# Weight tiles in DRAM as two blocks of 2 KB rows, on eight cores

## The chip, the cores and the metric

The kernel runs on one Trainium2 chip, on all eight NeuronCores at once, each with its own copy of the inputs. A time is the device time of the slowest core in microseconds. An execution shown with its profile also has a span, from the first to the last instruction of its slowest core.

## The reference

It is one layer of a hybrid encoder for 512 positions of width 2048, in float32. Three groups of attention heads work side by side on one input projection, and a gated MLP with a causal convolution of width 3 follows:

```
h = rms_norm(x, norm1_g)
proj = h @ w_in                      # 2048 x 4424, split into q, k, v of the groups a, b, c and the indexer
oa = diff_attention(...)             # 4 heads, chunk-causal, two softmaxes per head
ob = sliding_window_attention(...)   # 8 heads, window of two chunks, learned sinks
oc = dsa_attention(...)              # 4 heads over the 128 keys that an indexer chooses
x = x + concat(oa, ob, oc) @ w_out   # 2048 x 2048
h = rms_norm(x, norm2_g)
g, u = split(h @ w_up)               # 2048 x 2 * 5632
x = x + (gelu(causal_dwconv(g)) * u) @ w_down   # 5632 x 2048
```

## The kernel before, in words

Each core computes 64 of the 512 positions, and two more ahead of them for the convolution. Keys and values of the 512 positions it computes itself, so every core reads all weights: 368 tiles, each of two k blocks of 128 rows and 512 columns, 512 KB in float32. Only the eight tiles of the block "ckv" are narrower (328 columns).

The tiles are used in one order, `IN_ORDER` and what follows: 72 of w_in, 32 of w_out (`OUT_AT`), 176 of w_up (`UP_AT`), 88 of w_down (`DOWN_AT`); each index `i` has its place in SBUF, `slot_of[i]`, worked out ahead. A place that was used before is free again when TensorE has done the tile in it, which it tells by `pair_done`; as the attention ends, more of SBUF becomes room for tiles (`more_slots`).

All weight tiles are loaded by one queue, SP's, in the order of use. `load_tile(i)` waits for the place (`wait_of[i]`), then issues one transfer (L586) that adds 16 to the semaphore of the place. The last tile alone is two transfers, one for each k block (L590), so that its first half can be used while the second is on its way. Between the first tiles the same queue loads x (L593 to L600), and at the end it stores the result (L612).

In the stages of w_in and w_out ScalarE (L731) and VectorE (L942) split each tile into a high and a low part, and TensorE multiplies three products of the parts (L1137 to L1139). In the stages of w_up and w_down TensorE multiplies the tile as it lies (L1216, L1152). Everything is in one program written out step by step (`program_steps`): beside the matmuls of each tile stand the small steps of attention, convolution and folding.

A tile lies in SBUF as 128 partitions of two k blocks of 512 columns, 4,096 bytes in a row. In DRAM it lies just so: the host orders each weight with `tiles(w)`, which gives (tile, 128, 2, columns), so that one partition's 4,096 bytes are in a row there too.

Of the kernel before, what the change touches and what calls it, by code (L numbers as in the profile page):

```python
# [59 lines left out]
W_IN_BLOCKS = [  # L60
    ("ckv", [(3584, 128), (4352, 72), (3712, 128)], (0, 1, 2, 3)),
    ("iq", [(3840, 512)], None),
    ("ak", [(512, 512)], (0, 1, 2, 3)),
    ("aq", [(0, 512)], None),
    ("av", [(1024, 512)], (0, 1, 2, 3)),
    ("cq", [(3072, 512)], None),
    ("bkv", [(2560, 512)], (2, 3)),
    ("bq0", [(1536, 512)], None),
    ("bq1", [(2048, 512)], None),
]  # L70
BLOCK = {name: b for b, (name, _, _) in enumerate(W_IN_BLOCKS)}
# [20 lines left out]
IN_TILES = PAIRS * len(W_IN_BLOCKS)  # L92
# [16 lines left out]
TILES = DOWN_AT + COLS * DOWN_PAIRS  # L109
# [21 lines left out]
def width(i):  # L131
    return sum(n for _, n in W_IN_BLOCKS[IN_ORDER[i][0]][1]) if i < IN_TILES else BLK
# [139 lines left out]
def trunk_kernel(nc, xT, xq, w_ckv, w_in, w_out, w_up, w_down, par_in, conv_in, lam_in, sinks_in, far_in, rel_bias, one_hot,  # L272
# [16 lines left out]
    for b in EVAC_ORDER:  # L289
        tiles = W_IN_BLOCKS[b][2]  # L290
# [21 lines left out]
    def tensor(name, shape, dt, offset):  # L312
        return nc.alloc_sbuf_tensor_at(name, [P, *shape], dt, offset=offset)
# [135 lines left out]
    slot_of, use_of, wait_of, used = [], [], [], {}  # L449
# [9 lines left out]
    w_raw = {a: tensor(f"w_raw{n}", [2, BLK], F32, a) for n, a in enumerate(used)}  # L459
# [6 lines left out]
    def sem(name):  # L466
        return nc.alloc_semaphore(name)
# [3 lines left out]
    x_second_in, last_half_in = sem("x_second_in"), sem("last_half_in")  # L471
    raw_in = {a: sem(f"raw_in{n}") for n, a in enumerate(used)}
# [97 lines left out]
    @block.sync  # L570
    def _(sp):
        def load_tile(i):
            if wait_of[i]:

                sp.wait_ge(pair_done, wait_of[i])
            if i < IN_TILES:
                b, j = IN_ORDER[i]
                src = w_in[(b - 1) * PAIRS + j] if b else w_ckv[j]
            elif i < UP_AT:
                src = w_out[i - OUT_AT]  # L580
            elif i < DOWN_AT:
                src = w_up[i - UP_AT]
            else:
                src = w_down[i - DOWN_AT]
            if i < TILES - 1:
                sp.dma_start(w_raw[slot_of[i]][:, :, 0:width(i)], src).then_inc(raw_in[slot_of[i]], 16)  # L586
            else:

                for k in range(2):
                    sp.dma_start(w_raw[slot_of[i]][:, k, :], src[:, k, :]).then_inc(last_half_in if k else raw_in[slot_of[i]], 16)  # L590


        sp.dma_start(x_raw[:, :, 0, :], xT[0, :, :, 0, :]).then_inc(x_in[0], 16)  # L593
        sp.dma_start(par[:], par_in).then_inc(par_loaded, 16)
        load_tile(0)
        sp.dma_start(x_raw[:, :, 1, :], xT[0, :, :, 1, :]).then_inc(x_second_in, 16)
        for i in range(1, TILE_NO["iq", PAIRS - 1] + 1):
            b, j = IN_ORDER[i]
            if b == BLOCK["ckv"]:
                sp.dma_start(x_raw[:, :, 2 * j:2 * j + 2, :], xT[j]).then_inc(x_in[j], 16)  # L600
            load_tile(i)
            if i == TILE_NO["iq", 0]:
                sp.dma_start(lam_rows[:], lam_in).then_inc(lam_loaded, 16)
                sp.dma_start(sinks[:], sinks_in).then_inc(lam_loaded, 16)
        sp.dma_start(kmask_ac[0:ROWS, :], mask_ac).then_inc(masks_loaded, 16)
        sp.dma_start(flag[0:ROWS, :], row_flag).then_inc(masks_loaded, 16)
        sp.dma_start(far_bias[:], far_in).then_inc(masks_loaded, 16)
        for i in range(TILE_NO["iq", PAIRS - 1] + 1, TILES):
            load_tile(i)
        for n, (_, cols) in enumerate(OUT_PARTS):  # L610
            sp.wait_ge(out_ready, n + 1)
            sp.dma_start(out[:, cols], resid[0:OWN, cols]).then_inc(stored, 16)  # L612
        sp.wait_ge(stored, 16 * len(OUT_PARTS))
# [855 lines left out]
```

## Time and profile before

| what | us |
|---|---|
| median of 3 runs | 684.61 (683.63 to 684.83) |
| the profiled execution, its own time | 687.76 |
| its span (core 0, the slowest) | 685.9 |
| spans of cores 1 to 7 | 680.7, 678.4, 683.5, 678.7, 682.6, 682.5, 678.8 |
| TensorE busy on core 0 | 636.1, 93% of the span |
| VectorE, ScalarE, GpSimd busy | 232.7, 221.4, 58.2 |
| moved by DMA | 198.49 MB in 60667 packets, mean 289 GB/s |

Times within the trace are counted from the first instruction of the core that is looked at. The granted clock is TensorE's share of its full speed, 0.995 to 1.000 on all cores here. A DMA share is the busy time of the core's 16 DMA engines over a stretch, where 1.00 is all of them busy all the time; a packet that waits for its data counts as busy. A share slightly over 1.00 comes from packets that begin in a stretch and end behind it.

### The profile page before, as it was taken

Reading aid. Unit: us, or ns where it says so; the run is one execution under the profiler, and the core shown is the slowest. Engines: PE = TensorE matmul, PEld = TensorE weight load, DVE = VectorE, ACT = ScalarE, POOL = GpSimd, SP = SyncE. Lnnn points to the kernel's source line nnn. Section 1 sums busy time; section 2 is a strip of 40 time slices with the busy share of each in tenths; the row PEclk is TensorE's granted clock in tenths of the full one; section 3 lists DMA queues with packets and bytes.
Section 4 is the critical chain, followed back from the end, with each engine's and each line's share of the span. In section 5 each row is a group of like instructions: output and inputs, shape, how many; then the busy total and the mean of one; then the engine's idle time right before and its main releaser. Section 6 shows DMA issues by size and latency. Waiting matters only on the chain.

```text
span 685.9 us, 7058 instructions; the slowest of 8 cores (678.4 to 685.9 us)
## 1 busy us (share of the span) xinstructions
PE 636.1 (93%) x2660; PEld 319.5 (47%) x2660; DVE 232.7 (34%) x418; ACT 221.4 (32%) x381; POOL 58.2 (8%) x73
## 2 busy tenths in 40 slices
PE   5999999999997999999999999999999998676776
PEld 4778878886854666663333333333333332111111
DVE  3665347876478768770111001110111010000000
ACT  5866235237376778851111101110111010000000
POOL 2010000300364431000000000000000000000000
PEclk9999999999999999999999999999999999999999
DMA  7999522266996899999999999999999999999994
GB/s 229 300 311 340 199 93 92 77 223 215 321 315 189 258 294 333 317 346 331 323 345 332 325 344 321 337 340 320 336 337 329 333 330 327 337 335 321 347 312 161
DMA packets 60667, 198.49 MB, mean 289 GB/s; under 512 B 6950, under 2 KB 13878, under 8 KB 60568
## 3 DMA queue, kind: packets, MB, share of 16 engines
q1 hardware_dynamic: 60042, 196.47, 86.7%
q0 software_dynamic: 592, 1.58, 1.3%
q8 instruction: 21, 0.34, 0.2%
q14 instruction: 12, 0.10, 0.1%
HBM read 197.46 MB, written 0.57 MB: 289 GB/s over the span
## 4 chain that ended last, share of the span: by engine, by line
PE 70%; DMA 19%; DVE 5%; SPq 2%; ACT 2%; issue 1%; ACTq 0%; DVEq 0%
PE bank L1216 22%; DMA w_raw<-in_w_down 17%; PE bank L1152 13%; PE bank L1137 9%; PE bank L1138 9%; PE bank L1139 9%; DVE w_lo L942 3%; DMA x_raw<-in_xT 2%; SPq L586 2%; PE bank L1378 1%; ACT w_hi L731 1%; PE bank L1352 1%; PE bank L1239 1%; PE bank L1334 1%; DVE soft L1039 1%
## 5 line engine op out<-in xcount | busy, mean ns | idle before, releaser
L1216 PE MATMUL bank<-w_raw,x2T 128*66 128x512 f32 x352 | 155.4, 594 | 0.0
L942 DVE TENSOR_TENSOR w_lo<-w_raw,w_hi 128x1024 fp32r<-128x1024 f32 (+1 forms) x104 | 123.9, 1204 | 58.1 <-ACT w_hi L731 57.9
L731 ACT ACTIVATE w_hi<-w_raw 128x1024 fp32r<-128x1024 f32 (+1 forms) x104 | 106.2, 1031 | 52.7 <-PE bank L1139 49.2
L1152 PE MATMUL bank<-w_raw,gated 128*64 128x512 f32 x352 | 92.4, 621 | 31.0 <-DMA w_raw<-in_w_down 29.3
L1137 PE MATMUL bank<-w_hi,acts_hi 128*128 128x512 f32 (+2 forms) x304 | 119.6, 393 | 1.1 <-DVE w_lo L942 1.1
L1138 PE MATMUL bank<-w_lo,acts_hi 128*128 128x512 f32 (+2 forms) x304 | 115.8, 381 | 0.0
L1139 PE MATMUL bank<-w_hi,acts_lo 128*128 128x512 f32 (+2 forms) x304 | 115.4, 380 | 0.0
L1216 PEld LDWEIGHTS bank<-w_raw,x2T 128*66 128x66 f32 x352 | 47.3, 138 | 97.4 <-issue 97.2
L1152 PE MATMUL bank<-w_raw,x2T 128*64 128x512 f32 x352 | 80.4, 598 | 0.0
L1108 DVE SCALAR_TENSOR_TENSOR conv<-bank,conv_par,conv 128x64 f32<-128x64 f32 x88 | 18.9, 278 | 159.1 <-ACT conv L891 158.7
L1152 PEld LDWEIGHTS bank<-w_raw,gated 128*64 128x64 f32 x352 | 20.1, 137 | 102.0 <-DMA w_raw<-in_w_down 80.0
L1137 PEld LDWEIGHTS bank<-w_hi,acts_hi 128*128 128x128 f32 (+1 forms) x304 | 54.0, 178 | 21.7 <-issue 6.2
L1139 PEld LDWEIGHTS bank<-w_hi,acts_lo 128*128 128x128 f32 (+1 forms) x304 | 53.7, 177 | 14.9 <-issue 0.6
L1138 PEld LDWEIGHTS bank<-w_lo,acts_hi 128*128 128x128 f32 (+1 forms) x304 | 54.1, 178 | 13.1 <-issue 1.3
L731 ACT ACTIVATE g_nat<-bank,rstd2g 66x512 f32<-66x512 f32 x11 | 7.5, 685 | 153.7 <-PE bank L1216 153.7
L1152 PEld LDWEIGHTS bank<-w_raw,x2T 128*64 128x64 f32 x352 | 23.3, 136 | 47.4 <-issue 46.6
L1124 DVE TENSOR_TENSOR resid<-bank,resid 64x512 f32<-64x512 f32 (+1 forms) x5 | 2.9, 577 | 124.0 <-PE bank L1384 124.0
L731 ACT ACTIVATE d_nat<-bank 128x512 f32<-128x512 f32 (+1 forms) x5 | 2.5, 511 | 124.7 <-PE bank L1152 124.7
L1137 PE MATMUL bank<-w_hi,oT_hi 128*66 128x512 f32 x64 | 26.4, 413 | 0.0
L1138 PE MATMUL bank<-w_lo,oT_hi 128*66 128x512 f32 x64 | 25.2, 393 | 0.0
L1139 PE MATMUL bank<-w_hi,oT_lo 128*66 128x512 f32 x64 | 25.2, 393 | 0.0
L1120 DVE TENSOR_TENSOR gated<-bank,gelu_g 128x256 f32<-128x256 f32 x11 | 4.7, 425 | 53.2 <-PE bank L1378 53.2
(172 smaller groups left out, 434.4 us busy)
## 6 DMA issues: line engine op xcount, KB each, us to landing
w_raw<-in_w_up SPq DMA_DIRECT2D x176, 512.0 KB, 18.8
w_raw<-in_w_down SPq DMA_DIRECT2D x87, 512.0 KB, 19.3
w_raw<-in_w_in SPq DMA_DIRECT2D x64, 512.0 KB, 11.8
w_raw<-in_w_out SPq DMA_DIRECT2D x32, 512.0 KB, 8.1
x_raw<-in_xT SPq DMA_DIRECT2D x7, 512.0 KB, 11.4
w_raw<-in_w_ckv SPq DMA_DIRECT2D x8, 328.0 KB, 11.6
resid<-in_xq POOLq DMA_DIRECT2D x1, 528.0 KB, 9.7
x_raw<-in_xT SPq DMA_DIRECT2D x2, 256.0 KB, 5.7
```

What stands on the lines that cost most here:

```text
L586: sp.dma_start(w_raw[slot_of[i]][:, :, 0:width(i)], src).then_inc(raw_in[slot_of[i]], 16)
L731: ins = nc.scalar.activation(dst, src, ACT.Copy, scale=scale)
L942: v.tensor_tensor(w_lo[slot][:, :, 0:m], w_raw[slot][:, :, 0:m], wide(w_hi[:, i % HI_RING, :, 0:m]), ALU.subtract).then_inc(lo_ready, 1)
L1039: v.tensor_tensor_reduce(s, bank[b][0:ROWS, 0:keys], biases, 1.0, first, ALU.add, ALU.min, neg_max[0:ROWS, c]).then_inc(logits_ready, 1)
L1108: ins = v.scalar_tensor_tensor(conv[:, j, :], window, cp[:, tap:tap + 1], conv[:, j, :], ALU.mult, ALU.add)
L1137: nc.tensor.matmul(o, l_hi, r_hi, start=start, stop=False)
L1138: nc.tensor.matmul(o, l_hi, r_lo, start=False, stop=False)
L1139: return nc.tensor.matmul(o, l_lo, r_hi, start=False, stop=stop)
L1152: ins = nc.tensor.matmul(bank[b][OWN * k:OWN * (k + 1), :], lhs(k), w_raw[slot_of[i]][:, k, :], start=first, stop=last)
L1216: ins = nc.tensor.matmul(bank[b][0:ROWS, :], x2T[:, 2 * j + part, :], w_raw[slot_of[i]][:, part, :], start=j == 0 and part == 0, stop=j == ...
L1239: ins = nc.tensor.transpose(bank[b][:, j * ROWS:(j + 1) * ROWS], src[0:ROWS, j * P:(j + 1) * P], ident[0:ROWS, 0:ROWS])
L1334: nc.tensor.matmul(bank[b][0:ROWS, 0:keys.shape[-1]], qT[r, f, :], keys, start=True, stop=True).then_inc(shared_full, 1)
```

## The change

Each weight tile but those of "ckv" lies in DRAM as two blocks, one for each k block: (tile, 2, 128, 512) in place of (tile, 128, 2, 512). A block is 128 rows of 2,048 bytes. The tile in SBUF is the same as before; the one transfer for it now takes each partition's 4,096 bytes from two places, 256 KB apart. The two transfers of the last tile take a whole block each, where they took every second half row. The new order is made by the host ahead of the launch.

```
             else:
                 src = w_down[i - DOWN_AT]
-            if i < TILES - 1:
+            if i < IN_TILES and b == BLOCK["ckv"]:
                 sp.dma_start(w_raw[slot_of[i]][:, :, 0:width(i)], src).then_inc(raw_in[slot_of[i]], 16)
+            elif i < TILES - 1:
+                sp.dma_start(w_raw[slot_of[i]][:], src.rearrange("k p n -> p k n")).then_inc(raw_in[slot_of[i]], 16)
             else:
                 for k in range(2):
-                    sp.dma_start(w_raw[slot_of[i]][:, k, :], src[:, k, :]).then_inc(last_half_in if k else raw_in[slot_of[i]], 16)
+                    sp.dma_start(w_raw[slot_of[i]][:, k, :], src[k]).then_inc(last_half_in if k else raw_in[slot_of[i]], 16)
...
+    def by_block(w):
+        return w.transpose(0, 2, 1, 3)
...
-        "w_in": np.concatenate([tiles(block_cols(b)) for b in range(1, len(W_IN_BLOCKS))]),
-        "w_out": w_out, "w_up": w_up, "w_down": w_down,
+        "w_in": by_block(np.concatenate([tiles(block_cols(b)) for b in range(1, len(W_IN_BLOCKS))])),
+        "w_out": by_block(w_out), "w_up": by_block(w_up), "w_down": by_block(w_down),
```

## Rows read from the trace of the kernel before

**Rows 1.** The page's transfer rate in 40 slices of the span, GB/s, core 0

```profile
GB/s 229 300 311 340 199 93 92 77 223 215 321 315 189 258 294 333 317 346 331 323 345 332 325 344 321 337 340 320 336 337 329 333 330 327 337 335 321 347 312 161
```

**Rows 2.** The chain that ended last, 548 us on: start us, us, what

```profile
557.19 39.47 DMA w_raw<-in_w_down x2
...
661.34 17.48 DMA w_raw<-in_w_down
```

**Rows 3.** Waits from 555 us: engine, line, released by: us, times, longest

```profile
PEld bank L1152 <- DMA w_raw<-in_w_down: 79.7, 62, 3.3
```

**Rows 4.** Core 0 by stretch: each engine busy (x), PEclk, DMA share, GB/s

```profile
28.00:40.00 12.00, 11.02 (x68) 8.89 (x67) 9.05 (x12) 9.03 (x14) 0.52 (x1) 1.00 1.00 321
...
44.00:75.00 31.00, 30.20 (x166) 24.16 (x166) 13.82 (x31) 16.23 (x31) 2.43 (x4) 1.00 0.99 329
...
230.00:235.00 5.00, 5.00 (x20) 2.59 (x19) 3.83 (x6) 3.24 (x6) 0.91 (x3) 1.00 0.45 167
...
235.00:290.00 55.00, 53.13 (x299) 34.81 (x298) 43.72 (x77) 44.09 (x90) 13.50 (x15) 1.00 1.00 316
...
290.00:557.00 267.00, 266.98 (x942) 97.40 (x942) 39.45 (x120) 47.18 (x95) 0.76 (x2) 1.00 1.00 333
...
673.00:675.00 2.00, 1.69 (x8) 0.20 (x4) 0.00 (x0) 0.00 (x0) 0.00 (x0) 1.00 1.02 400
```

**Rows 5.** Core 1 by stretch, same columns

```profile
28.00:40.00 12.00, 12.00 (x75) 9.78 (x74) 9.29 (x13) 9.98 (x15) 0.52 (x1) 1.00 1.01 323
...
235.00:290.00 55.00, 53.11 (x300) 34.94 (x298) 44.17 (x77) 43.84 (x90) 10.71 (x13) 1.00 0.99 311
...
290.00:557.00 267.00, 266.98 (x942) 96.90 (x942) 37.67 (x119) 45.71 (x94) 0.76 (x2) 1.00 1.00 334
...
673.00:674.00 1.00, 0.82 (x6) 0.20 (x4) 0.00 (x0) 0.00 (x0) 0.00 (x0) 1.00 0.43 164
```

**Rows 6.** DMA packets and queue of core 0, 290 to 557 us

```profile
DMA packets 24419, 88.94 MB, mean 333 GB/s; under 512 B 2732, under 2 KB 2746, under 8 KB 24399
...
q1 hardware_dynamic: 24346, 88.65, 99.1%
```

**Rows 7.** DMA packets and queue of core 0, 672 to 673 us

```profile
DMA packets 101, 0.36 MB, mean 363 GB/s; under 512 B 11, under 2 KB 11, under 8 KB 101
...
q1 hardware_dynamic: 101, 0.36, 89.0%
```

**Rows 8.** DMA packets and queue of core 2, 671 to 675 us

```profile
DMA packets 242, 0.39 MB, mean 98 GB/s; under 512 B 51, under 2 KB 51, under 8 KB 242
...
q1 hardware_dynamic: 242, 0.39, 25.8%
```

**Rows 9.** DMA packets and queue of core 0, 28 to 40 us

```profile
DMA packets 2454, 3.85 MB, mean 321 GB/s; under 512 B 148, under 2 KB 2022, under 8 KB 2453
...
q1 hardware_dynamic: 2421, 3.80, 98.4%
```

**Rows 10.** Issues by tensor (ns min/median/max), landing; SP's wait, 235 to 555 us

```profile
L586 SPq DMA_DIRECT2D w_raw<-in_w_up x176: 327/1218/3999, 246.2 to 522.1; - x176
...
DMA to landing us min/median/max: 10.4/18.8/21.3
...
L586 SPq DMA_DIRECT2D w_raw<-in_w_ckv x8: 565/1050/3847, 2.1 to 28.4; - x8
...
SPq L586 <- PE bank L1139: 51.3, 33, 5.6
```

**Rows 11.** Two stretches of 10 us, core 0 then core 1, columns as above

```profile
330.00:340.00 10.00, 10.00 (x32) 3.76 (x29) 0.42 (x1) 0.69 (x1) 0.00 (x0) 1.00 0.99 310
...
390.00:400.00 10.00, 10.00 (x47) 3.72 (x47) 1.72 (x8) 3.08 (x7) 0.00 (x0) 1.00 1.00 351
...
330.00:340.00 10.00, 10.00 (x30) 3.84 (x29) 0.42 (x1) 0.00 (x0) 0.00 (x0) 1.00 1.01 302
...
390.00:400.00 10.00, 10.00 (x46) 4.06 (x45) 2.15 (x9) 2.41 (x6) 0.00 (x0) 1.00 1.00 344
```


## The prediction

> **What bounds the kernel now.** I read the page's row of transfer rates first, then the chain that ended last, the waits of TensorE, the busy time by stretch on two cores, and the packets of single stretches. The rates show three lives of the queue: full to about 75 us, idle two thirds of the time while the attention inputs are computed, full again to the end [rows 1]. In the chain the reader is to see that from 557 us on it is nearly all one thing, the landing of a down tile: 39.5 us in one piece, and 17.5 us for the last [rows 2]. TensorE agrees: its weight loads stand 79.7 us for those tiles after 555 us [rows 3]. So the end is set by bytes over rate. The stretches say since when: at 230 to 235 us core 0's DMA engines are 0.45 busy, since tiles wait for free slots; from 235 us the share is 1.00, and it stays there to 557 [rows 4], with the rate as high to the last slices but two [rows 1]. Through the up stage TensorE lives from the tiles ahead and wins nothing on the queue; once they are used up the rate sets the end. A rate that is 1% lower over the run from 235 to 672 us (437 us) therefore ends the kernel 4.4 us later, and nothing covers it.
>
> What bounds the rate? Core 0 moves 333 GB/s from 290 to 557 us and core 1 moves 334, both with share 1.00 [rows 4, 5]. A share of 1.00 does not mean that the engines are at their limit: when core 1 has nearly finished its loads (164 GB/s at 673 us), core 0 goes to 400 GB/s [rows 4, 5]. I infer that these two cores draw on one memory, some 667 GB/s together. Packets of three stretches give the engine's own price. On core 0 at 672 us, 101 packets with 0.36 MB took 89.0% of 16 us of engine time, 14.24 us [rows 7]; on core 2 after 671 us, 242 packets with 0.39 MB, the 191 long ones 2 KB each, took 25.8% of 64 us, 16.5 us [rows 8]. With one price per packet and one per byte these two rows give 8.2 ns and 0.0373 ns per byte: 161 ns for 4 KB alone, 84.5 ns for 2 KB. Under load (290 to 557 us) 24346 packets with 88.65 MB took 99.1% of 16 times 267 us, 4234 us [rows 6]; 2732 of them are short and cost 8.2 ns each, so one of 4 KB takes 195 ns. So 34 of 195 ns are waits for something shared.
>
> **The change, part by part.** 359 of the 368 weight tiles (all but the eight ckv tiles and the last one, which was two transfers of 2 KB rows already) are read as 256 pieces of 2 KB where they were 128 of 4 KB. Bytes, tiles, slots, waits and instructions stay.
>
> *The engines.* One more packet per 4 KB: 8.2 ns. A 512 KB tile takes (128 + 16) x 8.2 ns + 524288 x 0.0373 ns = 20.7 us of engine time before and 21.8 after, the sixteen semaphore writes counted: the engines' own limit falls from 405 to 386 GB/s, still above 333. Lower bound of the cost: nothing, if the shared memory is the limit, for then the longer packet only eats into the 34 ns of stall. Upper bound: 8.2 of 195 ns, 4.2%, if the stalls stay as they are; times 437 us that is 18.4 us. The nearest row for shorter packets beside a second busy core is 28 to 40 us: 2421 packets with 3.80 MB [rows 9], 1.6 KB on the mean, whose own limit by the two prices is 3.80 MB over (2421 x 8.2 ns + 3.80 MB x 0.0373 ns)/16, 376 GB/s. It ran at 321 and 323 GB/s against 333 and 334 later [rows 4, 5]: an engine limit 7% lower, a rate 3.5% lower, so about half passes through. That would make 2.3% here, 10 us. But 4 KB stretches do no better: 44 to 75 us had 329 on core 0, 235 to 290 us had 316 and 311 [rows 4, 5]. And part of those short pieces are ckv rows of 1,312 bytes. I take 0.7%, nearer to the end where the memory is the limit, since 386 is still 16% above what is moved: 437 us x 0.7% = 3.1 us, bounds 0 and 18.4.
>
> What a page would make of it stands here by itself. The Trainium skill, "HBM Reference", Access, says that a core alone gets about 425 GB/s, bounded by its 16 engines, and two streaming cores of one memory about 358 each; the trace agrees in kind, with 400 and 333. By that rule the new limit of 386 would still be above the memory's share and the term would be 0, the sum 0.4 us in place of 3.5.
>
> *The addresses.* An engine's next pieces lay side by side before; now they alternate between two blocks 256 KB apart. No row shows what the memory makes of that. With 4 KB rows throughout, a stretch of 10 us ran at 310 and 302 GB/s on the two cores and another at 351 and 344 [rows 11]: the memory side moves by 7% both ways for reasons other than packet size, and on both cores together. I book 0 and keep 1.5% each way (6.5 us), a fifth of that swing.
>
> *The queue.* SP's issue of a tile takes 0.33 us when nothing blocks it, that of a ckv tile, with 256 pieces, at least 0.57 [rows 10]. So 0.24 us more on SP per tile, 0.24 x 359 = 86 us in all. SP has room: between 235 and 555 us it waited 51.3 us for TensorE's L1139 alone [rows 10], and the rate needs one issue in 524288 B / 333 GB/s = 1.57 us. Price 0; without that cover it would be 0.24 us per tile. If the queue holds a fixed number of pieces, it now holds half as many tiles: a tile lands 18.8 us after its issue [rows 10], so some 9 us of work would still be queued, and SP's longest wait for L1139 in that run is 5.6 us [rows 10]. Nothing runs dry. Nothing else is queued behind SP there but the tiles.
>
> *Start and end.* The eight iq tiles come between the ckv tiles, ahead of the first long matmuls: 4.2 MB, or 13 us at 321 GB/s. At 0 to 4.2% that is 0 to 0.5 us later for the first matmuls, and what follows on TensorE until 235 us would shift with it; I take 0.2. After 672 us core 0 is alone and engine-bound for about 3 us: 5% of it, 0.15; I take 0.2.
>
> Sum: 3.1 + 0.2 + 0.2 = 3.5 us on the profiled execution (687.76 us, of which 685.9 are span). That execution lies 3.15 us above the median of the runs, 684.61. So 691.3 for one like it, and 688.1 us for the median, 0.5% slower. What the measurement can't tell from no change is 0.2%, 1.4 us.
>
> **The rivals.** *Hidden altogether.* The shared memory is the limit and doesn't mind the pieces; the 34 ns of stall shrink to 26. For it: 400 GB/s alone and 333 beside another core; 321 and 323 being reached by packets of 1.6 KB. Against it: the stalls are not a hard ceiling, as the 351 of one stretch shows [rows 11]. Time: 684.6 + 0.4 = 685.0. Here too belongs that pieces are joined again, since the rows in SBUF are whole; against that stands that 2022 of 2454 packets at 28 to 40 us are under 2 KB [rows 9], though x lies in DRAM in rows of 4 KB.
>
> *The whole price lands.* Stalls come per byte, whatever the engine does, and 8.2 ns per packet stand on top: 684.6 + 18.4 + 0.4 = 703.4. For it: at 28 to 40 us the queue's engine time was 98.4% of 192 us, 189, against 161.5 by the two prices, a surcharge of 17%, when 4 KB packets had 4234 against 3503, 21% [rows 6, 9]: fewer stalls, but not few. Against it: the same numbers, since a surcharge that falls is time given back. The Trainium skill has a rule on this side, "DMA: Bandwidth & Descriptors", Why small descriptors are slow (HBM only): some 3 cycles per packet, so 67 in place of 64 for 2 KB of 32-byte beats. By it alone the engines lose 3 in 131 cycles, 2.3%, an estimate of 10 us; the row's 8.2 ns say 5%, and no run here shows what of it is left under load.
>
> *Faster: the memory likes the new order.* Both cores read the same tiles in step, and their streams collide; in blocks, sixteen engines stand closer together in DRAM, and shorter pieces let the other core in sooner. For it: both cores fall and rise together while their packets don't change [rows 11]. Against it: no row has such blocks. At 1.5% it gives 684.6 + 0.4 - 6.5 = 678.5. It decides once the rate is above 333 GB/s by more than (0.4 + 1.4)/437, 0.4%, that is above 334.4.
>
> **How the numbers follow.** Forecast, a part of the engine price passes (1.4 to 11 us slower): 0.38. Hidden, within 1.4 us: 0.27. The whole price or a memory that dislikes the blocks, over 11 us: 0.15. Faster: 0.20. So faster 0.20, same 0.27, slower 0.53. The time is 688.1 us. The range goes from 680 (the faster case but for its far third) to 703 (the whole price): about 0.08 is left out below and 0.06 above. The likeliest case alone has 686 to 696.
>
> **What would show it.** In the profile after: 359 x 128 more packets, some 46,000; from 290 to 557 us a rate of 330 or 331 on core 0 with share 1.00 and the chain still on w_down tiles from the middle of the 560s on. At the end alone, core 0 at 385 instead of 400. Landing of w_up tiles shorter if the queue counts pieces, SP's shortest issue 0.57. A rate of 333 or more says hidden, 320 the whole price. The prediction is wrong if the share leaves 1.00 after 235 us (the queue runs dry), or if the time changes while the rate in the long run doesn't.

## The result, and the profile after

The changed kernel takes 703.56 us, median of 4 runs (702.39 to 704.69), against 684.72 for the kernel before on the same chip: ratio 1.0278, interval 1.0258 to 1.0298, 18.8 us slower. The forecast was 688.1 with a range to 703. The time is that of the second rival, the whole price, 703.4. Times and ratios here and below are of executions in which no die ran at a lower granted clock, which leaves two of four for the kernel with 16 KB packets below.

The page after (slowest of the cores now core 1, span 701.8 us) shows the same bytes in 45,952 more packets, 359 x 128:

```profile
DMA packets 106619, 198.49 MB, mean 283 GB/s; under 512 B 6950, under 2 KB 13878, under 8 KB 106520
...
q1 hardware_dynamic: 105994, 196.47, 88.2%
```

Where the time went is read from the long stretch in which the queue sets the pace. Core 0 after, columns as in [rows 4]:

```profile
28.00:40.00 12.00, 11.72 (x71) 9.31 (x70) 9.88 (x14) 11.39 (x18) 0.52 (x1) 1.00 0.98 315
...
235.00:290.00 55.00, 53.09 (x298) 34.73 (x297) 43.72 (x77) 44.23 (x90) 13.42 (x15) 1.00 1.02 317
...
290.00:557.00 267.00, 266.98 (x943) 97.32 (x942) 39.71 (x120) 47.17 (x95) 0.76 (x2) 1.00 1.02 321
```

Core 1 after, columns as in [rows 5]:

```profile
28.00:40.00 12.00, 12.00 (x67) 9.82 (x66) 9.02 (x13) 9.81 (x16) 0.52 (x1) 0.88 0.98 310
...
235.00:290.00 55.00, 53.11 (x296) 34.40 (x295) 43.64 (x78) 43.74 (x91) 14.18 (x16) 1.00 1.00 302
...
290.00:557.00 267.00, 267.00 (x938) 97.72 (x938) 42.16 (x122) 48.91 (x97) 0.76 (x2) 1.00 1.01 320
...
688.00:692.00 4.00, 2.88 (x12) 0.40 (x8) 0.00 (x0) 0.00 (x0) 0.00 (x0) 1.00 1.00 381
```

From 290 to 557 us both cores move 321 and 320 GB/s where they moved 333 and 334 [rows 4, 5], with all engines busy as before. At the end, when core 0 is nearly done (128 GB/s), core 1 moves 381 GB/s at share 1.00; before, core 0 moved 400. Between 28 and 40 us, where new tiles and ckv tiles mix, core 0 moves 315 against 321 and core 1 310 against 323.

The chain after is one landing of a down tile behind the other, as before [rows 2], only more so (start us, us, what):

```profile
600.05 53.33 DMA w_raw<-in_w_down x4
...
654.71 26.75 DMA w_raw<-in_w_down x2
...
682.35 12.39 DMA w_raw<-in_w_down
```

And the packets of the long stretch, core 0 after, to be held against [rows 6]:

```profile
DMA packets 44313, 85.60 MB, mean 321 GB/s; under 512 B 2626, under 2 KB 2639, under 8 KB 44291
...
q1 hardware_dynamic: 44242, 85.29, 101.1%
```

With the two prices of the prediction (8.2 ns per packet, 0.0373 ns per byte) 44242 packets and 85.29 MB make 3544 us of engine time; the queue took 101.1% of 4272, 4319 us. The rest, 775 us, is stall: 9.1 us per MB, or 37 ns for 4 KB. Before it was 4234 less 3506 us on 88.65 MB, 8.2 us per MB or 34 ns [rows 6]. A share of 1.01 over 267 us is more than packets at the edge of the stretch can make: the recorded times of the packets overlap a little (more than 16 are under way in 37% of it). With 4272 us in place of 4319 the stall is 35 ns. Either way the stalls did not shrink by the longer packets at all.

### The profile page after: what moved, and what is told of

Its sections match the earlier page's. It is cut to its first block, busy times and chain, and to the rows that moved or that the text cites. A ratio compares the mean times of both kernels' runs of the same rounds, so it can differ in the third digit from the quotient of the medians.

```text
span 701.8 us, 7058 instructions; the slowest of 8 cores (696.6 to 701.8 us)
## 1 busy us (share of the span) xinstructions
PE 642.8 (92%) x2660; PEld 320.1 (46%) x2660; DVE 233.0 (33%) x418; ACT 221.7 (32%) x381; POOL 58.9 (8%) x73
## 4 chain that ended last, share of the span: by engine, by line
PE 69%; DMA 21%; DVE 5%; ACT 2%; SPq 1%; issue 1%; ACTq 0%; DVEq 0%
PE bank L1218 22%; DMA w_raw<-in_w_down 19%; PE bank L1154 12%; PE bank L1139 10%; PE bank L1140 10%; PE bank L1141 9%; DVE w_lo L944 3%; DMA x_raw<-in_xT 2%; ACT w_hi L733 1%; PE bank L1354 1%; PE bank L1380 1%; PE bank L1241 1%; PE bank L1336 1%; DVE soft L1041 1%; PE bank L1270 0%
## 5 line engine op out<-in xcount | busy, mean ns | idle before, releaser
L1154 PE MATMUL bank<-w_raw,gated 128*64 128x512 f32 x352 | 97.1, 635 | 38.8 <-DMA w_raw<-in_w_down 38.6
## 6 DMA issues: line engine op xcount, KB each, us to landing
w_raw<-in_w_up SPq DMA_DIRECT2D x176, 512.0 KB, 13.8
```

What stands on the lines that cost most here:

```text
L1154: ins = nc.tensor.matmul(bank[b][OWN * k:OWN * (k + 1), :], lhs(k), w_raw[slot_of[i]][:, k, :], start=first, stop=last)
```

## The experiments

Four kernels ran on one chip, on which the kernel before takes 692.6 us; ratios are taken on that chip.

**Two KB without the far blocks.** Each row keeps its place, with 256 bytes of gap between its halves:

```
+                sp.dma_start(w_raw[slot_of[i]][:], src[:, :, 0:BLK]).then_inc(raw_in[slot_of[i]], 16)
...
+        return np.pad(w, ((0, 0), (0, 0), (0, 0), (0, 64)))
```

> The tile lies in DRAM as 128 rows again, but each row's two halves of 2,048 bytes have a gap of 256 bytes between them, so each packet is 2 KB while an engine still reads almost in a row. Theory A (a fixed price of some 8.2 ns per packet lands whole, the stalls go with the bytes): 703 us, and 320 GB/s from 290 to 557 us, as in the changed kernel. Theory B (the price is that of the addresses: an engine that jumps 256 KB back and forth between two blocks): 685 us and 333 GB/s.

Measured: 1.0352 (1.0334 to 1.0371). Core 0 of this kernel:

```profile
290.00:557.00 267.00, 262.71 (x912) 94.86 (x912) 39.17 (x119) 46.57 (x95) 0.76 (x2) 1.00 1.01 313
```

The reader is to see 313 GB/s at share 1.01. The loss is there without any block 256 KB away, so theory B falls as the cause of it. (On this chip 4 KB packets move 330 GB/s in that stretch, as the kernel with half of the change shows below.) The ratio is higher than that of the change itself, which theory A does not say.

**Four KB with far rows.** Rows of eight tiles interleaved, 32 KB from one to the next:

```
+            return w[n // 8][:, n % 8]
...
+        return w.reshape(-1, 8, P, 2, BLK).transpose(0, 2, 1, 3, 4)
```

> Whole rows of 4,096 bytes, so packets of 4 KB as in the kernel before, but the rows of eight tiles are interleaved in DRAM, so that a tile's next row stands 32 KB further on. Theory A: 685 us, 333 GB/s, since the packets are the same. Theory B: slower, by 18 us or more, as now every packet of 4 KB follows a jump.

Measured: 1.0027 (1.0015 to 1.0040). Core 0 of this kernel:

```profile
290.00:557.00 267.00, 266.98 (x941) 97.47 (x941) 39.46 (x120) 47.16 (x95) 0.76 (x2) 1.00 1.01 328
```

A jump of 32 KB ahead of every packet costs 0.3%, a tenth of what the change cost. It is not nothing, but it is not the cause.

**One KB.** Four pieces per row with gaps:

```
+                sp.dma_start(w_raw[slot_of[i]][:].rearrange("p k (h n) -> p (k h) n", h=2), src[:, :, 0:BLK // 2]).then_inc(raw_in[slot_of[i]], 16)
...
+        return np.pad(w.reshape(-1, P, 4, BLK // 2), ((0, 0), (0, 0), (0, 0), (0, 64)))
```

> Four pieces of 1,024 bytes per row with gaps of 256 bytes: 512 packets per tile. Theory A: 3 x 8.2 = 24.6 ns on the 195 ns of 4 KB, 12.6% of 437 us = 55 us, so about 740 us and 296 GB/s. Theory B: 685 us. Theory C (a ceiling of the shared memory at some 667 GB/s for two cores, under which the engines' price is hidden until their own limit comes near): the engines' limit would be 351 GB/s, so 333 GB/s and under 690 us.

Measured: 1.0976 (1.0954 to 1.0998), 67 us where theory A had 55. Core 0 of this kernel, its stretch and its packets:

```profile
290.00:557.00 267.00, 249.75 (x846) 87.78 (x844) 38.65 (x112) 44.85 (x89) 0.76 (x2) 0.99 0.99 285
```

```profile
DMA packets 75962, 76.03 MB, mean 285 GB/s; under 512 B 2335, under 2 KB 75875, under 8 KB 75891
...
q1 hardware_dynamic: 75819, 75.30, 97.6%
```

This run decides between A and C. The engines' own limit, by the two prices, is 351 GB/s; under a ceiling of 333 the rate should have stayed there. It fell to 285, two cores together to some 570 GB/s, and the stalls stayed: 97.6% of 4272 us less 3430 us by the two prices leaves 739 us on 75.30 MB, 40 ns for 4 KB. Whatever the stalls are, they are not the slack under a ceiling. They come by the byte, at 570 GB/s for the two cores as at 667.

**Half of the change.** The blocks for w_in and w_out alone:

```
+            if i < UP_AT and not (i < IN_TILES and b == BLOCK["ckv"]):
+                sp.dma_start(w_raw[slot_of[i]][:], src.rearrange("k p n -> p k n")).then_inc(raw_in[slot_of[i]], 16)
```

> The blocks of the change for w_in and w_out alone; w_up and w_down lie as before. Theory A: these tiles come before the long full stretch of the queue, where TensorE and the free slots set the pace, so 1 to 3 us at most: 685 to 688 us; the other 16 to 18 us of the change are those of w_up and w_down. If the early stages carried the loss in place of the rate at the end, 695 us or more.

Measured: 1.0016 (1.0006 to 1.0025), 1.0 us. Core 0 of this kernel:

```profile
235.00:290.00 55.00, 53.08 (x299) 34.88 (x298) 43.98 (x76) 44.13 (x90) 11.84 (x14) 1.00 1.00 308
...
290.00:557.00 267.00, 266.98 (x941) 97.32 (x941) 38.81 (x120) 46.49 (x95) 0.76 (x2) 1.00 1.00 330
```

The long stretch is at 330 GB/s, and the kernel is almost as fast as before, though 96 of the 359 tiles have the new form. The early stages have room for a slower queue; the loss is that of w_up and w_down.

The next four ran together on another chip (the kernel before: 685.7 us).

**The changed kernel again**, nothing edited.

> The changed kernel itself once more, beside the others on one chip, since the gaps of the padded layout cost more (ratio 1.0352) than the blocks had (1.0278) on another chip. Theory A (price per packet, stalls by the byte): 1.027 to 1.030 again, so the rest of the padded layout is a price of the gaps. If the chip made it: 1.035.

Measured: 1.0271 (1.0252 to 1.0290). Core 0:

```profile
290.00:557.00 267.00, 266.85 (x939) 96.89 (x939) 38.75 (x120) 46.56 (x95) 0.76 (x2) 1.00 1.00 317
```

So the 1.0278 comes again. Of the 1.0352 above, some 0.7% are then the gaps' or that chip's: the changed kernel did not run there.

**Two transfers per tile.** The DRAM layout of the kernel before, halves of each row in turn:

```
+                for k in range(2):
+                    sp.dma_start(w_raw[slot_of[i]][:, k, 0:width(i)], src[:, k, :]).then_inc(raw_in[slot_of[i]], 16)
```

> The DRAM layout of the kernel before, but each tile in two transfers, one for each k block, so 2 KB out of every 4 KB row at a time: packets of 2 KB with neither blocks nor gaps, 16 more short packets per tile. Theory A: 8.2 ns + a sixteenth of it per 4 KB, ratio 1.027 to 1.031. Theory B (the address pattern of the blocks): 1.000 to 1.005.

Measured: 1.0356 (1.0335 to 1.0376), above theory A's 1.027 to 1.031. Core 0:

```profile
290.00:557.00 267.00, 264.05 (x921) 94.82 (x919) 38.29 (x119) 46.00 (x94) 0.76 (x2) 1.00 1.01 318
```

Same DRAM, packets of 2 KB, 318 GB/s: the loss is the packets'. Pieces of 2 KB that touch each other in whole blocks are the cheapest of the three forms; what the other two pay on top, 0.7% and 0.9%, was not taken apart (16 more short packets per tile, of 9 ns each, make some 0.4% of the second).

**Pairs of tiles, 8 KB.** If a packet has a price, longer ones should save it. Two tiles that stand side by side in SBUF, chosen by a new allocation of places from w_up on, come with one transfer:

```
+            if i in grouped:
+                sp.dma_start(w_group[grouped[i]][:], w[n // GROUP]).then_inc(raw_in[slot_of[i]], 16)
...
+        return w.reshape(-1, GROUP, P, 2, BLK).transpose(0, 2, 1, 3, 4)
```

> The other way: w_up and w_down lie in DRAM as pairs of tiles, 128 rows of 8,192 bytes, and two tiles that stand side by side in SBUF come with one transfer (130 pairs, the last four tiles alone). Theory A: a price of 8.2 ns is saved on every 8 KB, 4.1 of 195 ns per 4 KB, 2.1% of 437 us: ratio 0.987, 9 us faster, 340 GB/s from 290 to 557 us. Theory C (a ceiling of the shared memory that 4 KB packets reach already, and that 2 KB packets miss): ratio 1.000, 333 GB/s.

Measured: 1.0027 (1.0015 to 1.0039). Core 0, and SP's longest waits in its slowest core from 235 to 555 us (total us, times, longest us):

```profile
235.00:290.00 55.00, 53.12 (x299) 34.91 (x298) 43.94 (x76) 44.07 (x90) 13.12 (x14) 1.00 0.78 251
...
290.00:557.00 267.00, 266.98 (x941) 97.16 (x941) 38.69 (x120) 46.33 (x95) 0.76 (x2) 1.00 1.00 341
```

```profile
SPq L620 <- PE bank L1176: 61.1, 16, 10.1
```

The rate came as theory A says: 341 GB/s. The time did not, for from 235 to 290 us the queue ran dry, 0.78 at 251 GB/s where it had 1.00 at 316 [rows 4]. A pair waits for the later of two places; SP now stands up to 10.1 us for a matmul, where it stood 5.6 [rows 10]. That loses 55 x (316 - 251)/333 = 10.7 us, against 382 x (1 - 333.5/341) = 8.4 gained by the higher rate after 290 us: +2.3 worked out from core 0, +1.9 measured.

**Fours, 16 KB**, the same edit with GROUP = 4.

> The same with four tiles in one transfer, rows of 16,384 bytes (65 transfers for w_up and w_down, the last four tiles alone). Theory A: 6.2 of 195 ns saved, 3.2% of 437 us: ratio 0.980, 14 us faster, and one or two us less than that if the coarser grain at the end costs. Theory C: 1.000 or slower.

Measured: 1.0151 (1.0127 to 1.0174), 10.3 us. Core 0, and its slowest core, core 2:

```profile
235.00:290.00 55.00, 53.37 (x301) 34.95 (x300) 43.71 (x77) 44.45 (x91) 12.16 (x15) 1.00 0.69 221
...
290.00:557.00 267.00, 266.98 (x942) 97.29 (x942) 39.09 (x120) 46.74 (x95) 0.76 (x2) 1.00 1.00 343
```

```profile
235.00:290.00 55.00, 52.09 (x283) 34.99 (x282) 40.55 (x73) 41.21 (x87) 12.68 (x13) 0.94 0.60 186
```

343 GB/s, once more the rate of theory A (345 by the three prices of the last section), and a queue that is emptier still between 235 and 290 us: 176 to 227 GB/s on the eight cores. The slowest core sets the time, and there 55 x (316 - 186)/333 = 21.5 us are lost against some 8 to 11 gained (341 GB/s after 290 us there, 343 on core 0): 11 to 13 worked out, 10.3 measured.

The last two ran each on a chip of its own, beside the kernel before.

**Pairs that begin later**, from the 48th up tile on, with places free 40 tiles ahead:

```
+        if i >= UP_AT + BEGIN and (i - UP_AT) % GROUP == 0 and i + GROUP <= TILES - 4:
...
+                    and max(since[a] for a in r) <= i - LEAD]
```

> Pairs of 8 KB rows again, but only from the 48th up tile on, and only where both places of a pair come free at least 40 tiles ahead (103 pairs), so that the queue keeps its backlog where the early pairs ran it dry (251 GB/s from 235 to 290 us in place of some 314). Theory A: 4.1 of 195 ns on 206 tiles, 2.1% of 323 us, 7 us faster: ratio 0.990, from 235 to 290 us as in the kernel before, and 340 GB/s in the middle of the up stage. If larger packets don't pay in time (the rate they give is lost elsewhere again): 1.000 or more.

Measured: 0.9980 (0.9971 to 0.9990), the one version that beats both kernels, by 1.4 us where 7 were expected. Its slowest core, core 3:

```profile
235.00:290.00 55.00, 53.13 (x300) 34.94 (x299) 44.00 (x76) 44.09 (x90) 13.04 (x13) 1.00 1.01 303
...
340.00:557.00 217.00, 216.98 (x753) 75.22 (x753) 21.43 (x90) 30.77 (x70) 0.00 (x0) 1.00 1.00 339
...
664.00:670.00 6.00, 4.42 (x20) 1.23 (x22) 0.00 (x0) 0.00 (x0) 0.00 (x0) 1.00 0.72 271
```

The queue is full from 235 us on and gives 339 in the stretch of the pairs. But at 664 to 670 us it is only 0.72 busy, with the last tile still some 6 us from landing, and from 235 to 290 us it moves 303, where core 3 of the kernel before moves 317.

**Pairs in the middle alone**, the last 36 tiles single:

```
-        if i >= UP_AT + BEGIN and (i - UP_AT) % GROUP == 0 and i + GROUP <= TILES - 4:
+        if i >= UP_AT + BEGIN and (i - UP_AT) % GROUP == 0 and i + GROUP <= TILES - 36:
```

> As the pairs that begin later, but the last 36 tiles come alone in rows of 4 KB within the pairs. There the queue held 1 MB of 8 KB packets per engine, its share fell below 1.00 some 15 us before the last landing, and the engines ended far apart. If that tail took 2 us or more of the gain: ratio 0.994 to 0.996 (0.998 with the tail), though 32 tiles less have the larger packets (1 us). If the tail is not what was lost: 0.998 to 1.000.

Measured: 0.9994 (0.9983 to 1.0004). Its slowest core, core 3, then core 3 of the pairs that begin later and core 0 of the kernel before:

```profile
235.00:290.00 55.00, 53.12 (x299) 34.83 (x298) 43.75 (x77) 44.10 (x91) 13.94 (x15) 1.00 1.01 299
...
340.00:557.00 217.00, 216.98 (x751) 75.20 (x751) 21.43 (x90) 30.76 (x70) 0.00 (x0) 1.00 1.00 340
...
664.00:670.00 6.00, 5.42 (x18) 1.27 (x18) 0.00 (x0) 0.00 (x0) 0.00 (x0) 0.72 1.00 336
...
670.00:675.00 5.00, 4.30 (x16) 0.78 (x16) 0.00 (x0) 0.00 (x0) 0.00 (x0) 1.00 0.62 243
```

```profile
670.00:675.00 5.00, 4.49 (x24) 1.23 (x20) 0.00 (x0) 0.00 (x0) 0.00 (x0) 1.00 0.27 108
```

```profile
670.00:675.00 5.00, 3.47 (x14) 0.59 (x12) 0.00 (x0) 0.00 (x0) 0.00 (x0) 1.00 1.01 347
```

The queue is now full to 670 us, and less empty from there to 675: of 5.3 us of empty queue 3.4 are gone. (The granted clock of 0.72 does not set the end: from 643 to 677 us the chain waits for tiles to land.) The time is no better, though 32 tiles less in pairs should cost only 1 us: my account of the lost gain by its tail falls in the main. (The expectation's 1 MB per engine was too much: 33 us from issue to landing at 339 GB/s are 0.7 MB.)

The stretch from 235 to 290 us was slow again. On the eight cores the two kernels with late pairs move 296 to 312 there and 320 to 339 from 290 to 320 us, the kernel before 311 to 317 and 334 to 348; that is some 3 of the 5.6 us by which the pairs that begin later fall short. In both stretches the tiles come singly from rows that stand 8 KB apart, so far rows are the likeliest reason. It fits that from 290 to 320 us the kernel with far rows moves 320 to 326 on its cores, and the one with half of the change, whose up tiles lie in a line, 332 to 341 on the same chip; from 340 us on both move 327 to 329. Why far rows should cost more in one stretch than in the other was not tested, and the rest of the pairs' gain stays open.

## Why the prediction was wrong, point by point

The bound was read rightly: the rate of the queue from 235 us on sets the end, 1% of rate is 4.4 us, and nothing covers it. The price of a packet was nearly right too: 8.2 ns, an own limit of 386 GB/s after, and core 1 at its end measured 381. The trace keeps the time of every packet, and from 290 to 557 us the medians are 9 ns for 4 bytes, 84 for 2 KB (after) and 159 for 4 KB (before): 9 ns per packet and 0.0366 per byte. That the whole-price rival came within 0.2 us is so in part luck, as its 8.2 ns came from two short rows with rounded bytes.

The step that failed is the first term of the sum, "I take 0.7%, nearer to the end where the memory is the limit, since 386 is still 16% above what is moved: 437 us x 0.7% = 3.1 us". Measured, the rate fell from 333.5 to 320.5, and 437 x (333.5/320.5 - 1) = 17.7 us of the 18.8; the upper bound was 18.4. The reason given, a shared memory under whose limit a longer packet would hide, was an inference from 333 beside another core and 400 alone. That another core's traffic makes the stalls was not tested. That they are a ceiling, which a slower engine feels less, is refuted by the 1 KB packets and by the changed kernel itself: 37 ns of stall per 4 KB after, 40 with 1 KB packets, 34 before.

The packets of core 0 show why there was nothing to hide in. From 290 to 557 us before, the median 4 KB packet takes 159 ns, as long as those of the last microseconds, and the mean one 195. 16% of the packets take over 10 ns more than the median, some 0.2 us more each, and these make all of the stall. After, the median 2 KB packet takes 84 ns, the mean one 103, and 9% are held up. So the 34 ns are no wait in every packet that a longer one could use up: most packets wait for nothing, and each pays its price in full.

One more row of the kernel before could have told it. From 80 to 130 us its queue is idle some 70% of the time (core 0 before, packets and queue):

```profile
DMA packets 1207, 4.44 MB, mean 89 GB/s; under 512 B 128, under 2 KB 128, under 8 KB 1205
...
q1 hardware_dynamic: 1205, 4.41, 26.9%
```

26.9% of 800 us is 215 us; by the two prices 1205 packets with 4.41 MB need 174. The stall is 41 us on 4.41 MB, 38 ns for 4 KB. At 89 GB/s on the mean the packets stall as much as at 333, so mean load is not what makes them. (Tiles come in bursts there, so the mean says little of the load within a burst, and the row alone is no proof; it should have moved the 0.7% toward 4.2%.) The row that I did use, 28 to 40 us, let half pass through by comparing rates of stretches whose stalls differ: 27 us on 3.80 MB there, 30 ns for 4 KB, with x among the bytes [rows 9].

The Trainium skill, "HBM Reference", Specifications (TRN2) (the prediction puts it under Access), gives each of two streaming cores about 358 GB/s. 333 GB/s is under that, and the trace shows a price paid well below that share, so it was no ground for a term of 0. The Trainium skill, "DMA: Bandwidth & Descriptors", Why small descriptors are slow (HBM only), had the direction, and the estimate of 10 us from its 3 cycles per packet is about half of the 18.8 us measured.

The addresses, booked at 0: the far rows cost 0.3%, and the three forms of 2 KB lie within 0.9% of one another. So they matter at a tenth to a third of the packets' price, within the 1.5% that was kept.

The queue did what was said: it holds fewer tiles and never runs dry. Issues of w_up in the slowest core, core 1 (ns, min/median/max), and their landing:

```profile
L588 SPq DMA_DIRECT2D w_raw<-in_w_up x176: 368/1526/3233, 249.5 to 540.6; - x176
...
DMA to landing us min/median/max: 12.4/13.8/16.4
```

Landing fell from 18.8 us [rows 10] to 13.8, not to 9, so it does not count pieces alone, and the shortest issue is 0.37 us and not 0.57: it is not the number of pieces that made the ckv tile's issue long.

The start and end terms, 0.2 us each, are too small to be told from two profiled executions: the first up matmul starts at 308.6 us on core 0, before at 308.5, but on core 1 at 311.8 and 306.7, and over the eight cores from 1.0 us earlier to 5.1 later. (Core 1 had a granted clock of 0.88 from 28 to 40 us after the change, so the packets need not be the reason.)

The chances were badly placed: the whole price had 0.15 together with everything slower. The forecast's sign was right, its size by a factor of five too small.

## What to carry to other kernels

Where all DMA engines are busy and the kernel waits for them, count packets as well as bytes: a fixed price per packet lands whole in the time, even if the engines run far below the rate that they reach alone, for the stalls stay with the bytes. Test a supposed ceiling on a stretch of the same trace where the load is low: if packets stall as much there, it is no ceiling. And hold the median packet under load against one without: where they take the same time, a longer packet has nothing to hide in. And longer packets pay only if the transfers still start in time; the rate of the stretch says whether they are shorter, and the first stretch behind the change of places says what they cost.

## What the runs showed of the hardware that was not expected

The engine time of a long load is well described by three prices, over packets from 1 to 16 KB, on eight busy cores: 8.2 ns per packet, 0.0373 ns per byte, and a stall of 34 to 40 ns for every 4 KB, which hardly depends on the packet's size or on the rate. The rates from 290 to 557 us on core 0, the last column being what the sum gives: for 4 KB 152.8 ns by the bytes, 34 of stall and 8.2 for each packet, with 16 packets more for each 512 KB, over 16 engines (the 4 KB row is the one that the 34 ns are taken from; the 1 KB row was measured with gaps, on a chip that moves 330 GB/s with 4 KB packets):

| packet | GB/s measured | GB/s by the sum |
|---|---|---|
| 1 KB | 285 | 297 |
| 2 KB | 321 | 321 |
| 4 KB | 333 | 334 |
| 8 KB | 341 | 342 |
| 16 KB | 343 | 345 |

The single packets say the same: median and mean are 46 and 56 ns for 1 KB, 84 and 103 for 2 KB, 159 and 195 for 4 KB, 309 and 382 for 8 KB, which leaves 36 to 42 ns of stall for every 4 KB. The stalls are gone in the last microseconds of a core's loads (mean 159 ns per 4 KB packet on core 0 and 84 per 2 KB packet on core 2 [rows 7, 8]); that the core is alone then was not shown. What makes them, if it isn't the mean load, no run here took apart.
